# First convolution tap, tile scales, banks of the sums and the first branch's parts moved in a two-block transformer kernel

## The diff under test

The first tap is a multiplication on ScalarE (`conv_first`), written for several tiles in one turn early on. The scale of the six early tiles is done by GpSimd. `cc`, where the taps are summed, has six places instead of four. Group 1 of the sums uses banks 4 and 5, the others stay in 6 and 7. ScalarE empties a group's banks ahead of the weight cast of the same turn, and before group 2 a one-element activation loads the Gelu table. Two multiplications over H for the residual move into the attention. The first branch's two parts get a place of their own (`B0`, over `SUV`) and are made before the last gate tiles; branch 2 then takes the first shared place. The merged tiles' first halves are split while the last branch is still multiplied.

```diff
+        self.B0 = sb("B0", suv0, 2048, F32R).rearrange("p (q c) -> p q c", q=2)
...
-        self.cc = R4[:, 1600:1600 + 4 * 256].rearrange("p (a c) -> p a c", a=4)
+        self.cc = R4[:, 1600:1600 + EARLY * 256].rearrange("p (a c) -> p a c", a=EARLY)
...
+        b0 = 4 if g == 1 else 6
...
-                b = room(6 + ti, "nat", g, ti) if k == 0 else 6 + ti
+                b = room(b0 + ti, "nat", g, ti) if k == 0 else b0 + ti
...
-        B_ = [m.BH[:, q, i % 2, :].rearrange("p (k c) -> p k c", k=4) for q in range(2)]
+        B_ = [(m.BH[:, q, i % 2, :] if i > 0 else m.B0[:, q, :]).rearrange("p (k c) -> p k c", k=4) for q in range(2)]
...
+    def conv_first(i):
+
+        act.wait_ge(*at("kw2"))
+        act.wait_ge(*(at("conv2 scaled", i) if i < EARLY else now("act_conv")))
+        e.mul(m.cc[:, i % EARLY, :], m.cb[:, i % EARLY, 0:256], m.VW[:, W_CONV + 4 * i:W_CONV + 4 * i + 1]).then_inc(*mark("act_conv", "conv2 tap", i, 0))
...
+        for j in {3: (0, 1), 4: (2, 3), 5: (4,), 6: (5, 6)}.get(i, (i,) if i > 6 else ()):
+            conv_first(j)
...
+    def nat(s):
+        if s % 4 == 3:
+            nat_out(s // 4)
+        hi(P_NAT + s + 3)
...
-    for s in range(9, 13):
-        nat(s)
+    hi(P_NAT + 12)
+    act.wait_ge(*now("act_sums"))
+
+    e.activation(m.JK[:, 0, 0:1], m.eg[:, 0:1], ACT.Gelu_apprx_tanh).then_inc(*mark("act_sums", "table"))
+    nat_out(2)
+    for s in range(10, 13):
+        hi(P_NAT + s + 3)
...
+    for ti in range(2):
+        act.wait_ge(*at("out", "bt", 0, ti))
+    act.wait_ge(*at("in", "sc2", 15))
+    e.copy(m.B0[:, 0, :], m.BTf[:, 1024 * BPOS[0]:1024 * BPOS[0] + 1024]).then_inc(*mark("act_merge", "branch hi", 0))
...
-        act.wait_ge(*(at("in", "br", i - 2, 7) if i > 1 else at("in", "gate", 31)))
+        act.wait_ge(*(at("in", "br", 1, 7) if i == 3 else at("in", "gate", 31)))
...
-    branch_hi(0)
     branch_hi(1)
+    branch_hi(2)
...
-        if i < 2:
-            branch_hi(i + 2)
-    act.wait_ge(*at("in", "br", 3, 7))
+        if i == 1:
+            branch_hi(3)
     for c in range(8):
+        act.wait_ge(*at("in", "br", 2 if c < 4 else 3, 7))
...
-        dve.wait_ge(*at("out", "qkv", i))
-        if i < EARLY:
-            e.tensor_tensor(cb[:, 3:259], cb[:, 3:259], m.ZB, ALU.mult).then_inc(*mark("dve_conv", "conv2 scaled", i))
-            dve.wait_ge(*now("dve_conv"))
-        if i > 3:
-            dve.wait_ge(*at("silu", i - 4))
-        e.tensor_scalar(m.cc[:, j, :], cb[:, 0:256], cw(0), None, ALU.mult).then_inc(*mark("dve_conv", "conv2 tap", i, 0))
+        dve.wait_ge(*at("conv2 tap", i, 0))
...
-        if n < 20:
-            ti = n - 18
-            e.scalar_tensor_tensor(H[:, ti, :], H[:, ti, :], m.fr[:, ti:ti + 1], m.gbc, ALU.mult, ALU.mult).then_inc(*mark("dve_norm2", "residual", ti))
...
+        elif u in (9, 12):
+            ti = u // 3 - 3
+            e.scalar_tensor_tensor(H[:, ti, :], H[:, ti, :], m.fr[:, ti:ti + 1], m.gbc, ALU.mult, ALU.mult).then_inc(*mark("dve_norm2", "residual", ti))
+    for n in range(24, 28):
         gate(n)
...
     branch_lo(0)
+    for n in range(28, 32):
+        gate(n)
     branch_lo(1)
...
+            if i == 3 and mo > 5:
+                merged_lo(mo - 6)
...
+    pool.wait_ge(*at("out", "scales"))
+    for i in range(EARLY):
+        pool.wait_ge(*at("out", "qkv", i))
+        cb = m.cb[:, i, 3:259]
+        e.tensor_tensor(cb, cb, m.ZB, ALU.mult).then_inc(*mark("pool_conv", "conv2 scaled", i))
```

More of the change, by code:

```diff
@@ L341, in __init__ @@
         KDT = take("KDT", 2048)
+        suv0 = at[0]
         SUV = take("SUV", 2048)
@@ L1410, in conv_in @@
         e.copy(m.cb[:, i % EARLY, 3:259], PS[:, banks.of("qkv", i), 0:256]).then_inc(*mark("act_conv", "out", "qkv", i))
+    def conv_first(i):
+        act.wait_ge(*at("kw2"))
+        act.wait_ge(*(at("conv2 scaled", i) if i < EARLY else now("act_conv")))
+        e.mul(m.cc[:, i % EARLY, :], m.cb[:, i % EARLY, 0:256], m.VW[:, W_CONV + 4 * i:W_CONV + 4 * i + 1]).then_inc(*mark("act_conv", "conv2 tap", i, 0))
     def conv_silu(i):
         act.wait_ge(*at("conv2", i))
-        e.activation(m.QT[:, i, :], m.cc[:, i % 4, :], ACT.Silu).then_inc(*mark("act_conv", "silu", i))
+        e.activation(m.QT[:, i, :], m.cc[:, i % EARLY, :], ACT.Silu).then_inc(*mark("act_conv", "silu", i))
     for i in range(12):
@@ L1425, in act_program, with nat_out @@
             conv_silu(i - EARLY)
[L1427 to L1431, removed]
+        for j in {3: (0, 1), 4: (2, 3), 5: (4,), 6: (5, 6)}.get(i, (i,) if i > 6 else ()):
+            conv_first(j)
+    def nat_out(g):
         for ti in range(2):
-            src = PS[:, 6 + ti, :]
-            act.wait_ge(*(at("in", "nat", g, 0) if ti == 0 else at("nat", s)))
+            src = PS[:, banks.of("nat", g, ti), :]
+            act.wait_ge(*(at("in", "nat", g, 0) if ti == 0 else at("nat", 4 * g + 3)))
             if g == 0:
@@ L1684, in branch_hi @@
     def branch_hi(i):
-        if i in (0, 2):
+        if i == 2:
             for ti in range(2):
@@ L2149, in dve_program @@
         lo(i + 6)
-        j = i % 4
+        j = i % EARLY
         cb = m.cb[:, i % EARLY, :]
@@ L2519, in dve_program @@
             key_norm(1)
-    for n in range(24, 32):
+        elif u in (9, 12):
+            ti = u // 3 - 3
+            e.scalar_tensor_tensor(H[:, ti, :], H[:, ti, :], m.fr[:, ti:ti + 1], m.gbc, ALU.mult, ALU.mult).then_inc(*mark("dve_norm2", "residual", ti))
+    for n in range(24, 28):
         gate(n)
@@ L2525, in branch_lo, with merged_lo @@
         dve.wait_ge(*at("branch hi", i))
-        if i > 1:
-            dve.wait_ge(*at("in", "br", i - 2, 7))
-        e.tensor_tensor(m.BH[:, 1, i % 2, :], m.BTf[:, 1024 * BPOS[i]:1024 * BPOS[i] + 1024], m.BH[:, 0, i % 2, :].bitcast(F32),
+        if i == 3:
+            dve.wait_ge(*at("in", "br", 1, 7))
+        hi, lo_ = (m.BH[:, q, i % 2, :] if i > 0 else m.B0[:, q, :] for q in range(2))
+        e.tensor_tensor(lo_, m.BTf[:, 1024 * BPOS[i]:1024 * BPOS[i] + 1024], hi.bitcast(F32),
                         ALU.subtract).then_inc(*mark("dve_merge", "branch lo", i))
     branch_lo(0)
+    for n in range(28, 32):
+        gate(n)
     branch_lo(1)
+    def merged_lo(c):
+        dve.wait_ge(*at("MT hi", c))
+        e.scalar_tensor_tensor(m.hT[1][:, c, :], m.MT[:, c, :], 0.5, m.hT[0][:, c, :].bitcast(F32), ALU.mult, ALU.subtract).then_inc(*mark("dve_merge", "MT lo", c))
     n = 0
@@ L2548, in dve_program @@
                 n += 1
+            if i == 3 and mo > 5:
+                merged_lo(mo - 6)
         if i < 2:
             branch_lo(i + 2)
-    for c in range(8):
-        dve.wait_ge(*at("MT hi", c))
-        e.scalar_tensor_tensor(m.hT[1][:, c, :], m.MT[:, c, :], 0.5, m.hT[0][:, c, :].bitcast(F32), ALU.mult, ALU.subtract).then_inc(*mark("dve_merge", "MT lo", c))
+    for c in range(2, 8):
+        merged_lo(c)
     for c in range(8):
```

## What the kernel has to compute

```python
def causal_depthwise_conv(x, w):            # K = 4 taps, 1536 channels
    xp = jnp.pad(x, ((0, 0), (K - 1, 0), (0, 0)))
    out = xp[:, 0:S, :] * w[0]
    for k in range(1, K):
        out = out + xp[:, k:k + S, :] * w[k]
    return out

# second_block
h = rms_norm_2(x, norm1_g[l])
proj = h @ w_in[l]
...
qkv = jax.nn.silu(causal_depthwise_conv(qkv, conv_w))
...
projected = jnp.einsum("bsiw,iwd->bsid", branches, w_branch[l])
gates = jax.nn.sigmoid(gate_logits.reshape(B, S, N_BRANCHES, D_MODEL))
merged = jnp.sum(gates * projected, axis=2)
x = x + merged @ w_out[l]
```

## Where the time went without the edit

| what | value |
|---|---|
| median of 3 runs | 1676.54 us (1675.49 to 1677.02) |
| the profiled execution, its own time | 1680.89 us |
| its span | 1679.1 us |
| TensorE busy | 1505.8 us (90%) |
| VectorE busy | 559.2 us (33%) |
| ScalarE busy | 414.1 us (25%) |
| GpSimd busy | 112.1 us (7%) |
| twelve full-width matmuls of `nat` (one piece) in the chain of waits at full granted clock | 2.74 us |
| TensorE busy, 1200 to 1300 us from the start | 100.00 us |

### One profiled run, no edit

How to read it: one execution, slowest core, us unless ns; L and a number is a source line. 1 busy time by engine, 2 the same in 40 slices (tenths; PEclk the granted TensorE clock), 3 DMA queues, 4 the chain that set the end, 5 groups by cost and what they waited for, 6 DMA issues and landing times.

```text
span 1679.1 us, 18735 instructions
## 1 busy us (share of the span) xinstructions
PE 1505.8 (90%) x7823; PEld 892.1 (53%) x7823; DVE 559.2 (33%) x986; ACT 414.1 (25%) x855; POOL 112.1 (7%) x115
## 2 busy tenths in 40 slices
PE   9999999987887878888878878899999999999999
PEld 8684433322322322223223223287889899978887
DVE  6573300100100101001001001087775654868743
ACT  5342010000000000000000000065733654446532
POOL 2010000000000000000000000030520200600000
PEclk9999999999999999999999999999999999999999
DMA  9325899999999999999999999945332334545554
GB/s 382 126 101 219 343 389 436 430 431 431 432 429 431 430 429 432 431 430 433 428 433 428 434 426 435 397 146 164 110 104 82 126 115 153 185 148 189 183 195 138
DMA packets 43317, 511.50 MB, mean 305 GB/s; under 512 B 5072, under 2 KB 5328, under 8 KB 27488
## 3 DMA queue, kind: packets, MB, share of 16 engines
q1 hardware_dynamic: 41472, 506.10, 74.0%
q10 hardware_dynamic: 1760, 4.19, 0.8%
HBM read 509.23 MB, written 1.05 MB: 304 GB/s over the span
## 4 chain that ended last, share of the span: by engine, by line
PE 57%; DMA 32%; DVE 6%; ACT 3%; issue 1%; POOL 0%; ACTq 0%; SPq 0%; DVEq 0%; POOLq 0%
DMA sb_ring<-in_w_gate_up 31%; PE PS L712 10%; PE PS L751 8%; PE PS L778 8%; PE PS L1161 6%; PE PS L812 4%; PE PS L844 3%; PE PS L730 2%; PE PS L917 2%; PE PS L620 2%; PE PS L811 2%; PE PS L509 1%; PE PS L517 1%; PE PS L512 1%; DVE sb_wp L2065 1%
## 5 line engine op out<-in xcount | busy, mean ns | idle before, releaser
L712 PE MATMUL PS<-sb_ring,sb_XG 128*64 128x512 f32 x2048 | 487.7, 632 | 102.0 <-DMA sb_ring<-in_w_gate_up 102.0
L712 PEld LDWEIGHTS PS<-sb_ring,sb_XG 128*64 128x64 f32 x2048 | 153.3, 145 | 430.7 <-issue 281.3
L2084 DVE TENSOR_TENSOR sb_SL<-sb_SL,PS 128x512 f32<-128x512 f32 x32 | 20.5, 683 | 793.2 <-PE PS L712 793.2
L751 PE MATMUL PS<-sb_ring,sb_HT 128*64 128x512 f32 x1024 | 228.0, 601 | 22.6 <-DMA sb_ring<-in_w_down 8.0
L2065 DVE TENSOR_TENSOR sb_wp<-sb_raw,sb_wp 128x1024 fp32r<-128x1024 f32 x157 | 202.5, 1290 | 95.0 <-ACT sb_wp L1357 93.9
L1357 ACT CAST sb_wp<-sb_raw 128x1024 fp32r<-128x1024 f32 x160 | 167.0, 1046 | 127.9 <-PE PS L1161 57.5
L778 PE MATMUL PS<-sb_hr,sb_wp 128*128 128x256 f32 x1296 | 164.5, 286 | 3.8 <-ACT sb_hr L1693 2.7
L751 PEld LDWEIGHTS PS<-sb_ring,sb_HT 128*64 128x64 f32 x1024 | 84.2, 138 | 156.1 <-issue 124.9
L778 PEld LDWEIGHTS PS<-sb_hr,sb_wp 128*128 128x128 f32 x1296 | 158.7, 193 | 7.6 <-issue 4.1
L1369 ACT ACTIVATE sb_SL<-PS 128x512 f32<-128x512 f32 x32 | 17.4, 594 | 520.8 <-PE PS L712 520.8
L812 PE MATMUL PS<-sb_hr,sb_wp 128*128 128x512 f32 x256 | 89.1, 401 | 2.8 <-DVE sb_hr L2568 2.8
(11 more groups left out here) (403 smaller groups left out, 1393.2 us busy)
## 6 DMA issues: line engine op xcount, KB each, us to landing
sb_ring<-in_w_gate_up SPq DMA_DIRECT2D x59, 4096.0 KB, 39.9
sb_ring<-in_w_down SPq DMA_DIRECT2D x29, 4096.0 KB, 40.1
sb_raw<-in_w SPq DMA_DIRECT2D x160, 512.0 KB, 3.3
sb_ring<-in_w_gate_up SPq DMA_DIRECT2D x9, 2048.0 KB, 9.1
sb_ring<-in_w_in SPq DMA_DIRECT2D x12, 1024.0 KB, 16.8
sb_ring<-in_w_down SPq DMA_DIRECT2D x5, 2048.0 KB, 13.8
sb_ring<-in_w_out SPq DMA_DIRECT2D x4, 1024.0 KB, 15.1
sb_ring<-in_w_gate_up SPq DMA_DIRECT2D x2, 1024.0 KB, 9.3
```

The costliest lines, as they stand in the source:

```text
L712: ins = e.matmul(PS[64 * g:64 * g + 64, b, :], m.XG[:, k, r0:r0 + 64], m.ring[s][:, (2 * g + q) * 512:(2 * g + q) * 512 + 512], start=(k = ...
L751: ins = e.matmul(PS[64 * g:64 * g + 64, b, :], m.HT[:, c % 8, (c // 8) * 64:(c // 8) * 64 + 64], m.ring[s][:, a * 1024 + g * 512:a * 1024 ...
```

## Timing with the edit

Run time stayed within half a per cent, down by 0.47%.

The changed kernel takes 1668.6 us (median of 4 runs, 1666.62 to 1670.03) against 1676.53 us (4 runs, 1675.49 to 1677.02): 7.9 us less, a ratio of 0.9953 with a 95% interval of 0.9935 to 0.997, that is 5.0 to 10.9 us. The forecast was 1663.2 us. The profiled execution took 1668.07 us, with a span of 1665.9 us against 1679.1 us before.

What follows compares the result with a forecast made beforehand. The prediction took VectorE to set the pace through the convolution, with TensorE full between its waits. Savings of 2.1 + 3.6 + 2 + 5.6 = 13.3 us gave 1663.2 us, range 1659.5 to 1669 us.

Steps and rivals of the forecast that it cites:

- The convolution: Convolution: VectorE sets the pace; relieved of some 6 us, it lets TensorE regain 2.1 us from four gaps and four slow pieces.
- The banks: Second group of sums: banks 4 and 5 remove the 1.89 us wait and 1.7 us of slow clock, 3.6 us together.
- Group 2: Before the fourth group: copy first and early table cut the 2.58 us gap to about 0.5 us; 2 us net.
- TensorE stays full between these places, so the savings add up.: Between the four places TensorE has no idle time, so their savings sum to 13.3 us.
- The merge: Merge: waits of 2.71 us and 1.42 us go, 4.1 us, plus 1.5 us for slower clock after the first gap.
- The feared side: Convolution: late GpSimd scales and ScalarE taps starve VectorE, weight casts slip 1.2 us in twelve tiles, ending at 1678 us; slower 0.02.

## Looking back

### Why the forecast had the direction, and where its sum failed

The change was forecast to save 13.3 us (1663.2 us); it saved 7.9 us (1668.6 us), and the time lies only 0.4 us inside the range of 1659.5 to 1669 us. That it lies inside is partly luck: a relief counted too small made up for a cost that the forecast did not have. Lengths from the traces are counted from the first transposes of the second block, since the first block is unchanged and varies.

**The main cause of the gain** is that VectorE was relieved in the convolution, and next to it that the first branch's parts got a place of their own. With the scale and the first tap put back on VectorE the kernel took 1672.67 us, 4.1 us more; with the merge put back it took 1672.24 us, 3.6 us more. The traces agree: the small matmuls of the decay, which wait for VectorE, began 74.0 us after the first transposes before the change, 73.0 us with only scale and tap put back, and 68.0 us in the changed kernel. One part of the change costs: with the cast put back ahead of the emptying of the banks the kernel took 1666.03 us, 2.6 us less. Putting the other banks back (1668.67 us) or the early Gelu table with the early emptying of group 2 (1668.09 us) changed nothing that is clear of the noise. These differences are not shares of the 7.9 us. They add up to about 5 us, because the wait of 1.89 us before the second group of sums, and the slow clock behind it, came back in none of these kernels: several parts of the change each keep it away. The two multiplications for the residual were not put back; from the first triangular product to the first branch the kernel with the cast put back took 216.2 us, and the one before took 216.4 us without its 2.71 us gap, so no effect of theirs shows.

**The convolution: right, undersized.** The forecast read from the chain of waits that VectorE sets the pace there, and gave 2.1 us to its relief. The gaps went; with scale and tap put back they cost 4.1 us in the timed runs. The forecast counted four gaps and four slow pieces. The trace up to the first triangular product is 5.0 us longer: 2.50 us in tiles 6 to 11, 1.53 us in the nine pieces of the sums, and the rest at the decay, whose operations come behind all those splits on VectorE.

**The banks: right wait, its cause read too short.** The forecast gave 3.6 us to banks 4 and 5: a gap of 1.89 us and the slow clock behind it. Both went, but the banks were not needed for it. With the banks as before and the cast ahead of the copy as before, the wait was only 0.37 us, the granted clock stayed at 1.00 there, and the kernel took 1665.15 us. The copy that TensorE had waited for stood behind a cast, the cast behind a raw piece, and the raw piece behind VectorE. The profile named the last link (ScalarE's copy) and the forecast stopped there. Where VectorE kept scale and tap, but the banks and the order were the new ones, the wait was gone as well; whether by the banks or by the order was not run. It gained little: the decay then held TensorE up for 2.61 us, so the 3.6 us could not be added to a convolution that is still slow.

**Group 2: right wait, no gain.** The forecast saw that VectorE, full just behind, would take back part of the 2.58 us gap before the fourth group of sums, which waited for the banks of group 2 to be emptied, and kept 2 us. It takes all: with table and copy late again the gap is 1.52 us, a wait of 1.22 us at the transposed tiles vanishes, and the way from the first transposes to the first triangular product is 96.38 us against 96.36. On the table itself the profile shows 1.28 us for each load:

```profile
1158.65 1.28 ACT L1473 ACT_TABLE_LOAD   x1
1159.95 0.21 ACT L1473 ACTIVATE sb_sm<-sb_sm 128x16 f32<-128x16 f32 x1
```

The Trainium skill's page "ScalarE activation tables: per-element evaluation and per-set limits" (section "What a function is on this engine") puts two functions in different sets one load of 1283 ns apart; the trace agrees. The change moved the load of the Gelu table off TensorE's path, and that gave nothing here.

**The step that failed: "TensorE stays full between these places, so the savings add up."** It was full at the pace of before. After the change it met waits that had not been there: 1.79 us for the decay (0.26 us before), and 0.52 and 1.32 us in the triangular solve, 3.6 us in all, with the granted clock at its lower level of 1.2 GHz behind the first:

```profile
1164.00:1168.00 4.00, 4.00 (x7) 1.91 (x6) 1.20 (x5) 3.94 (x18) 0.00 (x0) 0.50 0.02 4
```

Most of this is not the lag of a faster TensorE but a part of the change that the forecast had counted as a plain help. ScalarE, which works in order, now waits for TensorE to end a group before it casts, so the next casts, VectorE's splits and the small operations behind them all come late. With the cast first again, the first wait was 0.67 us and the other two were gone; the second block was 3.5 us shorter in the trace, and the kernel took 1666.03 us against 1677.31 us for the kernel before timed beside it, 11.3 us less. The forecast had put this cost at nothing.

**The merge: right, oversized.** Of 5.6 us forecast, 4.5 came: the gap of 2.71 us went, with 1.3 us of slow clock, but at the merged product only 0.52 of 1.42 us. VectorE's split of the first merged tile stands in its program behind a weight split and behind the branch tile before, and began at 1454.26 us, when TensorE was done:

```profile
1452.22 1.78 DVE L2088 TENSOR_TENSOR sb_wp<-sb_raw,sb_wp 128x1024 fp32r<-128x1024 f32 x1 [0.51 <-ACT sb_wp L1361]
1453.93 0.41 DVE L2571 SCALAR_TENSOR_TENSOR sb_SC<-sb_R,PS 128x256 f32<-128x256 f32 x1
...
1454.26 0.41 DVE L2556 SCALAR_TENSOR_TENSOR sb_hr<-sb_NN,sb_hr 128x256 fp32r<-128x256 f32 x1
```

**The feared side did not come.** The forecast's strongest way to the other side was that scales and taps come late and VectorE starves. ScalarE waited 1.0 us in all for GpSimd's six scales (1.26 us each in the trace), and VectorE's first wait for a cast behind the start of the convolution's taps was 0.70 us at 1146.60 us, after the last tap.

**Left open:** the traces put the second block 10.2 us shorter, the medians 7.9 us. The interval (5.0 to 10.9 us) holds both, and the runs here do not tell them apart.

### What to carry to other kernels

When a matmul waits for a copy, follow the chain further back: the copy may stand behind a cast and that behind a transfer which another engine's lateness held up, and then the relief of that engine can remove the wait with the same banks. On an engine that works in order, an operation that must wait for TensorE does not belong ahead of one that is ready. A part that shows nothing when it is put back alone may still have removed a wait that another part removes as well. Savings at separate waits add up only if every chain between them can also come earlier; look at how much idle time the small operations between have left.

### What the runs showed of the hardware

The same wait was followed by a slow clock in some traces and not in others. Ahead of the first tile of the second block's hidden layer TensorE waits 2.76 us in each of two traces; behind it the granted clock was 0.57 in the changed kernel (first fence, a window of its trace) and 1.00 in the kernel with scale and first tap back on VectorE (second fence):

```profile
1482.00:1486.00 4.00, 3.30 (x12) 2.90 (x13) 1.57 (x3) 0.30 (x1) 0.00 (x0) 0.57 0.34 114
```

```profile
1488.00:1492.00 4.00, 3.82 (x22) 3.42 (x23) 1.42 (x2) 0.77 (x2) 0.00 (x0) 1.00 0.40 131
```

The last stage is 1.4 us shorter in the second (209.71 against 211.08 us), with the same instructions in it. Elsewhere the clock stayed up behind gaps of 1.04 and 1.52 us before group 3 of the sums, and fell behind 2.43 us in the same place, as it did behind the 2.58 us before the change. A microsecond or two between single traces of this kernel can be this alone. The Trainium skill's page "TensorE: Matmul & The Clock Gate" (section "What's actually happening") has two levels, 1.2 and 2.4 GHz, and calls the number of matmuls at the lower one after a kernel's start "run-variable". The 0.50 of one stretch above is the lower level, and these two traces show such a variation behind a wait in the middle of a kernel.

The other spread is in the first block, the same code in all eight kernels; in the changed kernel TensorE waits 111.5 us there for the transfer of the experts' weights: it took from 1090.5 to 1097.6 us, more than most of the effects sought here. Only lengths counted from the first transposes of the second block made these readable.
